# Gathers of 128 expert rows issued as two gathers of 64 rows

## The diff under test

The index list is held as two lists, `experts[0]` for partitions 0 to 63 and `experts[1]` for partitions 64 to 127, each in partitions 0 to 63 of its own tile. Each of the first 30 gathers is issued as two, one for each half of the partitions, each with 64 rows and 16 counts on the same semaphore; who waits for it waits for 32 counts. The loads of the last two choices stay as they were.

```diff
--- before.py
+++ after.py
@@ -346,7 +346,7 @@
         picked = sb("picked", [P, 2, TOPK])
         expert_f = sb("expert_f", [P, TOPK])
         expo = sb("expo", [P, PAIRS, TOPK])
-        experts = sb("experts", [P, PAIRS, GATHERS], U32)
+        experts = [sb(f"experts{half}", [P // 2, PAIRS, GATHERS], U32) for half in range(2)]
         last_rows = sb("last_rows", [P, 2, CHOICES - SPLIT], U32)
         last_halves = sb("last_halves", [P, 2, 2], U32)
         gate8 = sb("gate8", [P, PAIRS, GATHERS])
@@ -465,7 +465,7 @@
 
             first = GATHER_UNIT["uv" if n < SPLIT else table, n]
             slot = SLOT[first]
-            eng.wait_ge(rows_in[slot], 16 * sum(SLOT[u] == slot for u in GATHER_UNIT.values() if u <= first))
+            eng.wait_ge(rows_in[slot], 16 * sum(len(g[0]) for g, u in GATHER_UNIT.items() if u <= first and SLOT[u] == slot))
             return slots[slot + (n < SPLIT and table == "v")]
 
         row_loads = [(rms_row, a["kv_norm"])]
@@ -1372,7 +1372,7 @@
                                                     op0=ALU.mult, op1=ALU.add))
                 for half in range(2):
                     rows, slots = slice(half * P // 2, (half + 1) * P // 2), slice(half * GATHERS, (half + 1) * GATHERS)
-                    dve.tensor_copy(experts[rows, pair, :], expert_f[rows, slots]).then_inc(chosen, 1)
+                    dve.tensor_copy(experts[half][:, pair, :], expert_f[rows, slots]).then_inc(chosen, 1)
                     if pair == PAIRS - 1:
                         for x in range(2):
                             dve.tensor_scalar(last_rows[rows, x, :], expert_f[rows, slots][:, SPLIT - CHOICES:], 2.0, float(x),
@@ -1465,10 +1465,14 @@
                                                 ).then_inc(half_in[n - SPLIT][half], 16)
                     continue
                 if n < SPLIT:
-                    to, table, index = place_of_all(unit), a["peer_uv"], experts[:, pair, j:j + 1]
-                else:
-                    x = "uv".index(tables)
-                    to, table, index = place(unit), pairs_of_rows, last_rows[:, x, n - SPLIT:n - SPLIT + 1]
+                    for half in range(2):
+                        rows = place_of_all(unit)[half * P // 2:(half + 1) * P // 2, :]
+                        pool.indirect_dma_start(rows, None, a["peer_uv"],
+                                                bass.IndirectOffsetOnAxis(ap=experts[half][:, pair, j:j + 1], axis=0)
+                                                ).then_inc(rows_in[SLOT[unit]], 16)
+                    continue
+                x = "uv".index(tables)
+                to, table, index = place(unit), pairs_of_rows, last_rows[:, x, n - SPLIT:n - SPLIT + 1]
                 pool.indirect_dma_start(to, None, table, bass.IndirectOffsetOnAxis(ap=index, axis=0)
                                         ).then_inc(rows_in[SLOT[unit]], 16)
 
```

## The program it belongs to

```python
top_s, flat = lax.top_k(cand, PEER_TOPK)                 # 16 of 256 candidates, for each of 8 heads
experts = e1 * PEER_N_KEYS + e2                          # one of 128 * 128 experts
gate = jax.nn.softmax(top_s, axis=-1)
act = jax.nn.gelu(jnp.einsum('chkd,cd->chk', expert_u[e_c], x_c))
out = jnp.einsum('chk,chkd->cd', g_c * act, expert_v[e_c])
x = layer_norm(ALPHA * x + out, ln_ffn_g, ln_ffn_b)
```

## The kernel as it stood

| | us |
|---|---|
| median of 3 runs | 794.33 (794.32 to 794.39) |
| the profiled execution's own time | 793.72 |
| its span, slowest core (core 2) | 791.2 |
| spans of the 8 cores | 788.5 to 791.2 |
| PE busy | 523.4 (66%) |
| DVE busy | 259.6 (33%) |
| ACT busy | 66.3 (8%) |
| POOL busy | 46.2 (6%) |
| DMA | 266.68 MB, mean 337 GB/s |

### Its profile

One profiled execution on the slowest core, in us unless ns is written; L12 is line 12 of the kernel. 1 busy time (PEld: TensorE's weight loads), 2 busy tenths in 40 slices (PEclk: granted clock), 3 DMA queues, 4 the chain that ended last, 5 costly groups with the idle time before them and its releaser, 6 DMA issues.

```text
span 791.2 us, 7613 instructions; the slowest of 8 cores (788.5 to 791.2 us)
## 1 busy us (share of the span) xinstructions
PE 523.4 (66%) x3208; PEld 239.1 (30%) x3208; DVE 259.6 (33%) x633; ACT 66.3 (8%) x174; POOL 46.2 (6%) x44
## 2 busy tenths in 40 slices
PE   2999988778994865647699857586666333322333
PEld 2865763234331422222267312123422000000001
DVE  1767600022102211111100010044575954444435
ACT  0000000011002210100000000011112100000001
POOL 1000000000000000000000000000030231121400
PEclk9999999997997887978989979597875555555555
DMA  8999999999999999999999999999999999999995
GB/s 270 340 338 343 343 344 337 344 339 342 345 347 339 354 340 350 335 352 334 341 350 350 349 342 345 340 345 337 346 341 343 345 344 348 329 348 345 342 344 173
DMA packets 18194, 266.68 MB, mean 337 GB/s; under 512 B 2025, under 2 KB 2285, under 8 KB 3058
## 3 DMA queue, kind: packets, MB, share of 16 engines
q1 hardware_dynamic: 12976, 199.10, 73.2%
q0 software_dynamic: 5184, 67.11, 24.6%
q10 hardware_dynamic: 2, 0.00, 0.0%
HBM read 265.95 MB, written 0.26 MB: 336 GB/s over the span
## 4 chain that ended last, share of the span: by engine, by line
DMA 65%; PE 28%; DVE 3%; ACT 1%; issue 1%; another core or an unknown queue 1%; POOLq 0%; POOL 0%; SPq 0%; DVEq 0%
DMA t_ring<-stream 46%; DMA t_ring<-peer_uv,t_experts 14%; PE acc L556 8%; PE big L591 7%; DMA t_ring<-peer_uv,t_last_halves 5%; PE big L604 4%; PE big L748 2%; PE big L900 1%; DVE t_ring L1402 1%; PE att L639 1%; PE big L668 1%; PE fold L545 1%; ACT t_probs L955 1%; PE att L649 1%
## 5 line engine op out<-in xcount | busy, mean ns | idle before, releaser
L900 PE MATMUL big<-t_ring,t_diag 128*32 128x512 f32 x240 | 58.0, 1061 | 110.4 <-DVE t_diag L1408 110.4
L556 PE MATMUL acc<-t_ring,t_x_own 128*32 128x512 f32 x528 | 75.4, 669 | 33.9 <-DMA t_ring<-stream 33.9
L1402 DVE CUSTOM_DVE_ANT_0 t_ring<-t_ring,t_x_rep 128x2048 f32<-128x2048 f32 x32 | 73.3, 2291 | 70.4 <-DMA t_ring<-peer_uv,t_experts 69.8
L1101 DVE STREAM_TRANSPOSE t_partial<-acc 128x512 f32<-128x512 f32 (+1 forms) x37 | 25.9, 700 | 172.5 <-PE acc L556 159.3
L1472 POOL DMA_INDIRECT t_ring<-peer_uv,t_experts x30 | 35.1, 1172 | 677.3 <-DVE t_experts L1375 557.3
L900 PEld LDWEIGHTS big<-t_ring,t_diag 128*32 128x32 f32 x240 | 6.0, 140 | 162.2 <-DVE t_diag L1408 160.7
L591 PE MATMUL big<-t_x_all,t_ring 128*128 128x256 f32 x224 | 54.1, 403 | 0.0
L591 PEld LDWEIGHTS big<-t_x_all,t_ring 128*128 128x128 f32 x224 | 44.7, 202 | 9.7 <-issue 3.0
L604 PE MATMUL big<-t_ring,t_x_all 128*128 128x512 f32 x96 | 45.6, 630 | 0.0
L556 PE MATMUL acc<-t_ring,t_o_nsa 128*32 128x512 f32 x128 | 20.4, 726 | 29.1 <-DMA t_ring<-stream 29.1
L1088 DVE SCALAR_TENSOR_TENSOR t_bias<-t_c_nat,t_packed,t_bias 128x256 f32<-128x256 f32 x92 | 38.3, 477 | 0.0
(11 more groups left out here) (256 smaller groups left out, 487.9 us busy)
## 6 DMA issues: line engine op xcount, KB each, us to landing
t_ring<-stream SPq DMA_DIRECT2D x55, 2048.0 KB, 33.7
t_ring<-stream SPq DMA_DIRECT2D x15, 4096.0 KB, 33.9
t_ring_mid<-stream SPq DMA_DIRECT2D x5, 1024.0 KB, 34.7
t_ring_flat<-stream SPq DMA_DIRECT2D x5, 1024.0 KB, 36.2
t_ring<-stream SPq DMA_DIRECT2D x4, 1024.0 KB, 27.6
t_x_all<-x_all SPq DMA_DIRECT2D x1, 2048.0 KB, 10.2
t_mem_t<-mem_t SPq DMA_DIRECT2D x1, 2048.0 KB, 23.9
t_ring<-stream SPq DMA_DIRECT2D x1, 896.0 KB, 13.2
```

The costliest lines, as they stand in the source:

```text
L556: mm = pe.matmul(acc[lit(name) % 2][j * TOK:(j + 1) * TOK, :], tokens[:, GRP * m + j, :], w[:, j * 512:(j + 1) * 512], start=m == 0, stop= ...
L900: mm = pe.matmul(big[1][g * TOK:(g + 1) * TOK, :], diag[:, pair % 2, j, :], by_halves(rows)[:, g, :, :], start=n == 0, stop=n == SPLIT - 1)
L1101: dve.transpose(partial[:, n % 2, 0:cols], acc[n % 2][:, 0:cols]).then_inc(acc_taken[n % 2], 1)
L1402: dve.tensor_tensor_reduce(rows, rows, x2_rep[:, :], 1.0, 0.0, ALU.mult, ALU.add, dots[:, pair, j:j + 1]).then_inc(dotted, 1)
```

## Forecast, written ahead of the run

The prediction took bytes in flight through DMA, not GpSimd, to bound the kernel where the change acts. Adding 0.6 us for packets and 0.2 us for later second halves, 794.3 + 0.8 = 795.1 us, range 792.8 to 801 us.

## Timing with the edit

The edit cost 13.2% of the run time.

| | before | after |
|---|---|---|
| median, us (6 runs each) | 794.36 | 898.63 |
| lowest to highest, us | 793.44 to 796.28 | 896.83 to 904.5 |
| ratio after / before, 95% interval | | 1.1317 [1.1274, 1.1361] |
| profiled execution: time; span of the slowest core, us | 793.72; 791.2 | 897.4; 894.7 |
| spans of the 8 cores, us | 788.5 to 791.2 | 819.3 to 894.7 |

A forecast was written before the change was run, and what follows sets the result against it.

The forecast's parts named there:

- bound by bytes in flight, not by GpSimd: Where the change acts: DMA line limits at about 343 GB/s, gathers wait in line, 42 us from issue to landing.
- A pair of issues takes about 2.5 us: GpSimd's gather issues: a pair fits within the 6.1 us the line needs for 2.1 MB; some 37 us more issuing fit.
- 480 small packets: Software DMA queue: 30 added gathers bring 480 more small packets, 30 for each DMA engine, costing 0.6 us.
- 0.2 us for the later second half: Gathers after each freed slot: the second half, issued later, may leave another 0.2 us.
- The same rows move at the same rate: Gather line: the same 3,840 rows of 16 KB, 62.9 MB, still take 183 us at 343 GB/s.
- The strongest way to a slower end: Split gathers: writing 64 partitions only, or closing twice as often, runs at 329 GB/s, 191 instead of 183 us.

## Review

### Why the prediction missed

The forecast was 795.1 us, within 792.8 to 801 us; 898.63 us were measured.

The main cause: each gather now wrote 64 neighbouring partitions only, 0 to 63 or 64 to 127, and the slowest core then took in about 220 GB/s in place of 343. 62.9 MB of split gathers at 343 GB/s take 183 us, at 220 GB/s 286 us. That is 103 us, and the change cost 104.3 us. What shows it is that the same 60 gathers of 64 rows, filling even and odd partitions, took 797.62 us beside 797.40 us of the kernel before, ratio 0.9999 [0.9985, 1.0012]. This proves that the place of the 64 partitions costs the time. Why two gathers in a queue, one for each half, don't make up for each other is inferred: it fits 16 DMA engines that are all in the same half at the same time.

Point by point:

- *The kernel is bound by bytes in flight, not by GpSimd.* Right, and it is why the loss came through undiminished. Nothing stood between the DMA rate and the end: VectorE's wait for rows went from 69.8 to 173.0 us.
- *A pair of issues takes about 2.5 us, which is hidden.* Right. A gather's issue took 0.9 us at the median and the next followed about 0.3 us later, and with even and odd partitions both issues were there and cost nothing that could be measured.
- *The change adds 480 small packets, worth 0.6 us, and 0.2 us for the later second half.* The packets were counted rightly (5,184 became 5,664). Together with the second issues their price is zero within the interval of the even and odd kernel, -0.15% to +0.12%, or -1.2 to +1.0 us; the forecast's 0.8 us lies inside it and is neither confirmed nor refuted.
- *The same rows move at the same rate.* This is the step that failed. The forecast took over 343 GB/s because bytes and row sizes didn't change, and its sum has no term for which partitions one transfer writes. On the slowest core the gathers moved at about 220 GB/s. The rate of 343 had been read from gathers into all 128 partitions, and it held for those into every second one (334 to 348 GB/s).
- *The strongest way to a slower end: a gather that writes only 64 partitions, or completes twice as often, runs at 329 GB/s, which ends near 802 us.* The first of its two mechanisms was the right one, but its price came from the slowest slice of the old profile, in which no gather was confined to half of the partitions. Such a slice can't hold the price of a thing that hadn't happened yet. The term was 8 us where about 103 us were measured; the second mechanism, twice the completions, cost nothing that the even and odd kernel could show.

The Trainium skill bears on the failed step: "SBUF — State Buffer", section "Door 1: The DMA port swizzle", says that partitions 0 to 63 lie on 8 of the 16 ports through which DMA writes, 64 to 127 on the other 8, and that 0 to 31 reach as many ports as 0 to 63, with about 218 GB/s as the ceiling of 8 ports. By an estimate from that figure the split gathers take 62.9 MB / 218 GB/s = 289 us. The traces agree within 2%, and lie a little above that ceiling: 219 to 222 GB/s for two gathers of 64 partitions on the slowest core, and 218 to 220 for four of 32, which ended at 905.89 us (one run). That the limit sits in those ports, rather than elsewhere on the way to these partitions, is the Trainium skill's account; the runs show only that it goes with the partitions.

Why some cores suffered less: in the traced execution of the changed kernel the cores took from 819 to 895 us for the same number of gathers and bytes, the slowest at a steady 220 GB/s, and one fast core climbing from 274 to 380 GB/s. Calling partitions 0 to 63 upper and 64 to 127 lower, the change issues upper, lower, upper, lower. When the order was made upper, lower, lower, upper, every core took 902 to 910 us. This fits engines that drift apart until some write above while others write below, which takes twice the drift in that order. The drift of single engines wasn't watched, so this part is argued, not shown. What was expected of that order from such a drift came true in part: the fast cores lost their lead, but the slowest was to stay near 895 us and took 910, at 210 to 216 GB/s, and nothing here explains this further 3%.

The Trainium skill, "SBUF — State Buffer", section "Can I just issue two DMAs to hit both halves?", says that two transfers, one to each half, serialize. On the slow cores the trace agrees, with 220 GB/s; on the core that climbed to 348 and then 380 GB/s it does not, and there the measurement decides: a queue full of such pairs can move more than the 220 GB/s of the slow cores, but nothing in the kernel makes it do so.

### What to carry to other kernels

When a transfer is cut in two, look at which partitions each piece covers before counting packets and issues. If a stage is bound by DMA, cut by columns (+0.36% here) or by every second partition (no change here), not into partitions 0 to 63 and 64 to 127 (+13%). The kernel with every second partition left out one thing: its index lists were not reordered, so its rows landed in other partitions than those of their choices, and a kernel that computes the layer needs lists in that order. When DMA engines stay fully busy but GB/s fell, look first at the shape of the transfers, and not at who issues them; here it was where the bytes go.

### What the runs showed of the hardware

- On the slowest core, gathers into every second partition (64 of 128) ran at 334 to 348 GB/s, as before the change, gathers into 64 neighbouring ones at 219 to 222, and gathers into 32 neighbouring ones at 218 to 220. With 32, one of the eight cores rose from 240 to 308 GB/s.
- The order of halves matters: partitions 0 to 63 and then 64 to 127, with the order turned round in every second gather, gave 210 to 216 GB/s on all eight cores; always the same order gave about 220 GB/s on some cores and up to 380 on another. Which core sped up changed from execution to execution.
- One core moved 380 GB/s for 40 us (740 to 780 us of its span), a stretch in which the slowest core ran at 220. In the kernel before, with all eight cores at their full rate, none was above 343 GB/s over the 160 us from 620 to 780 us.
- Doubling the number of gathers, with 16 more completion counts each, was free within 0.15% when each piece went to every second partition; cutting rows of 16 KB into pieces of 8 KB came with 0.36%.
